# A two-block transformer kernel: the norm between sublayers spreads its mean from token sums and moves its multiplies to ScalarE

## The edit

- The mean is taken from per-token sums (one matmul column), scaled on VectorE and then spread over the partitions by two matmuls with the identity; before, it was summed with a matrix of ones over all 256 tokens. The sum of squares leaves its chunk 6 to TensorE.
- VectorE now subtracts the mean and multiplies by the inverse deviation in place (`z`, in five pieces: one, one, two, two, two chunks). ScalarE applies gain and bias twice, once into `H_hi` and once into `hf`; VectorE subtracts the two for `H_lo`, two chunks at a time.
- `z` is then already normalised, so the pass over it ahead of `ax` (two multiplies of 128x1024) and the copy of the inverse deviation are gone.
- In the opening TensorE takes the matmuls with `H_lo` one pair of chunks after those with `H_hi`.
- MLA opens with two blocks like the others. Its third block is rounded ahead of the first evacuation, and the sum of squares of the first latent is taken in the third block.
- The last boundary (`ln_last`) keeps its form in a function of its own.

```diff
-    "ln": dict(z_ready=8, zsum=6, squared=8, sqsum=6, ln_tok=1, ln_sum=1, ln_var=1, var=1, std=1, inv=1, rstd=1, centred=4, rstd_out=1, mod_hi=1, mod_lo=1, mod_row=1, mod_turn=1, mod_sum=1, hf=8, h_hi=8, h_lo=8, ax_ready=1),
+    "ln": dict(z_ready=8, zsum=6, squared=8, sqsum=5, ln_tok=1, ln_mean=1, ln_sum=1, ln_var=1, var=1, std=1, inv=1, rstd=1, centred=5, unit_ready=5,
+               mod_hi=1, mod_lo=1, mod_row=1, mod_turn=1, mod_sum=1, hf=4, h_hi=8, h_lo=4, ax_ready=1),
...
-                    for c in range(DC):
-                        act.wait_ge(s["hf"], n["hf"] + c + 1)
-                        nc.scalar.activation(H_hi[:, c, :], hf[:, c, :], ACT.Identity, bias=B1[:, c:c + 1]).then_inc(s["h_hi"], 1)
-                    act.wait_ge(s["rstd"], n["rstd"] + 1)
-                    copy(std[:, 1, :], ps[:, 5, S:2 * S]).then_inc(s["rstd_out"], 1)
+                    for q in range(4):
+                        for c in (2 * q, 2 * q + 1):
+                            act.wait_ge(s["unit_ready"], n["unit_ready"] + (c + 1 if q == 0 else q + 2))
+                            nc.scalar.activation(H_hi[:, c, :], z[:, c, :], ACT.Identity, bias=B1[:, c:c + 1], scale=G1[:, c:c + 1]).then_inc(s["h_hi"], 1)
+                        for c in (2 * q, 2 * q + 1):
+                            i = nc.scalar.activation(hf[:, c, :], z[:, c, :], ACT.Identity, bias=B1[:, c:c + 1], scale=G1[:, c:c + 1])
+                        i.then_inc(s["hf"], 1)
 
...
+                convert(kv.b - 1)
                 latent(0, 2)
-                convert(kv.b - 1)
+                latent(1, 2)
                 latent_std(0, KVR)
-                latent(1, 2)
...
+                mean, rstd = ps[:, 4, S:2 * S], ps[:, 5, S:2 * S]
+
+                def span(x, i):
+
+                    return (x[:, i, :], 1) if i < 2 else (x[:, 2 * i - 2:2 * i, :], 2)
+
+                def centre(i):
+                    if i == 0:
+                        dve.wait_ge(s["ln_sum"], n["ln_sum"] + 1)
+                        dve.wait_ge(s["z_ready"], n["z_ready"] + DC)
+                        dve.wait_ge(s["squared"], n["squared"] + DC)
+                    x, m = span(z, i)
+                    tt(x, x, mean if m == 1 else mean.unsqueeze(1).to_broadcast([P, 2, S]), ALU.subtract).then_inc(s["centred"], 1)
+
+                def scale(i):
+                    dve.wait_ge(s["centred"], n["centred"] + i + 1)
+                    x, m = span(z, i)
+                    tt(x, x, rstd if m == 1 else rstd.unsqueeze(1).to_broadcast([P, 2, S]), ALU.mult).then_inc(s["unit_ready"], 1)
+
+                def low(q):
+                    dve.wait_ge(s["hf"], n["hf"] + q + 1)
+                    r = slice(2 * q, 2 * q + 2)
+                    tt(H_lo[:, r, :], hf[:, r, :], H_hi[:, r, :].bitcast(F32), ALU.subtract).then_inc(s["h_lo"], 1)
+
+                gated(st, n, g, 0), gated(st, n, g, 1), zsum(n, 1), sqsum(n, 1)
+                convert_open(st, 0)
+                gated(st, n, g, 2), gated(st, n, g, 3), zsum(n, 2), zsum(n, 3), sqsum(n, 2), sqsum(n, 3)
+                gated(st, n, g, 4), gated(st, n, g, 5), zsum(n, 4), zsum(n, 5)
+                gated(st, n, g, 6), zsum(n, 6), sqsum(n, 4), gated(st, n, g, 7), sqsum(n, 5)
+                dve.wait_ge(s["ln_tok"], n["ln_tok"] + 1)
+                ts(tiny[:, 32:34], ps[:, 4, 0:2], 1.0 / D, None, ALU.mult).then_inc(s["ln_mean"], 1)
+                dve.wait_ge(s["ln_mean"], n["ln_mean"] + 1)
+                link(tt(tiny[:, 34:36], tiny[:, 32:34], tiny[:, 32:34], ALU.mult))
+                dve.wait_ge(s["ln_var"], n["ln_var"] + 1)
+                link(stt(tiny[:, 36:38], ps[:, 5, 0:2], 1.0 / D, tiny[:, 34:36], ALU.mult, ALU.subtract))
+                ts(tiny[:, 36:38], tiny[:, 36:38], 0.0, None, ALU.max).then_inc(s["var"], 1)
+                centre(0)
+                dve.wait_ge(s["std"], n["std"] + 1)
+                nc.vector.reciprocal(tiny[:, 40:42], tiny[:, 38:40]).then_inc(s["inv"], 1)
+                coefficients(sub + 1, n)
+                dve.wait_ge(s["rstd"], n["rstd"] + 1)
+                scale(0), centre(1), scale(1), centre(2), scale(2), low(0), centre(3), scale(3)
+                convert_open(st, 1)
+                low(1), centre(4), scale(4), low(2), low(3)
+
...
-                def full(c):
-                    dve.wait_ge(s["centred"], n["centred"] + c // 2 + 1)
-                    stt(hf[:, c, :], z[:, c, :], G1[:, c:c + 1], rstd, ALU.mult, ALU.mult).then_inc(s["hf"], 1)
-
-                def low(c):
-                    dve.wait_ge(s["h_hi"], n["h_hi"] + c + 1)
-                    stt(H_lo[:, c, :], hf[:, c, :], B1[:, c:c + 1], H_hi[:, c, :].bitcast(F32), ALU.add, ALU.subtract).then_inc(s["h_lo"], 1)
-
...
-                    full(0), full(1), centre(2), low(0), full(2), low(1), full(3), low(2), centre(3), full(4), low(3)
-                    convert_open(st, 1)
-                    for c in range(5, DC):
-                        full(c), low(c - 1)
-                    low(DC - 1)
-                    return
...
-                dve.wait_ge(s["rstd_out"], ln.n["rstd_out"] + 1)
-                rstd = std[:, 1, :].unsqueeze(1).to_broadcast([P, 4, S])
-                for h in range(2):
-                    r = slice(4 * h, 4 * h + 4)
-                    i = tt(z[:, r, :], z[:, r, :], rstd, ALU.mult)
-                link(i)
+                dve.wait_ge(s["unit_ready"], ln.n["unit_ready"] + 5)
                 gates(sub + 1, ln.n)
                 residual(LNA[:, 0, 8 * sub:8 * sub + 8], LNA[:, 1, 8 * sub:8 * sub + 8])
...
-                for k in range(DC):
-                    pe.wait_ge(s["h_hi"], st.n["h_hi"] - st.parts + k * st.parts // DC + 1)
+
+                def rounded(k):
+                    pe.wait_ge(s["h_hi"], st.n["h_hi"] - st.parts[0] + k * st.parts[0] // DC + 1)
                     if k == DC // 2:
                         wait_split(g.b + 1, 0)
                     for i in range(2):
@@ -1847,6 +1867,8 @@
                             for w in (whi, wlo):
                                 pe.matmul(ps[:, bank(g.p + i) + c, 0:S], w[(g.b + i) % RAW][:, r], H_hi[:, k, :],
                                           start=k == 0 and w is whi, stop=False)
+
+                def remainder(k):
                     whole(st, k)
                     for i in range(2):
                         for c in range(2):
@@ -1854,6 +1876,12 @@
                             m = pe.matmul(ps[:, bank(g.p + i) + c, 0:S], whi[(g.b + i) % RAW][:, r], H_lo[:, k, :], start=False, stop=k == DC - 1)
                             if k == DC - 1:
                                 m.then_inc(products, 1)
+
+                for q in range(5):
+                    if q < 4:
+                        rounded(2 * q), rounded(2 * q + 1)
+                    if q:
+                        remainder(2 * q - 2), remainder(2 * q - 1)
 
...
+                pe.wait_ge(s["zsum"], n["zsum"] + 6)
+                tokens(ps[:, 4, 0:2], acc[:, 0, :], start=True)
+                pe.wait_ge(s["z_ready"], n["z_ready"] + DC)
+                tokens(ps[:, 4, 0:2], z[:, 7, :], stop=True).then_inc(s["ln_tok"], 1)
+                pe.wait_ge(s["sqsum"], n["sqsum"] + 5)
+                tokens(ps[:, 5, 0:2], acc[:, 1, :], start=True)
+                pe.wait_ge(s["squared"], n["squared"] + DC - 1)
+                tokens(ps[:, 5, 0:2], sq[:, 6, :])
+                pe.wait_ge(s["squared"], n["squared"] + DC)
+                tokens(ps[:, 5, 0:2], sq[:, 7, :], stop=True).then_inc(s["ln_var"], 1)
+                pe.wait_ge(s["ln_mean"], n["ln_mean"] + 1)
+                over(ps[:, 4, S:2 * S], 32).then_inc(s["ln_sum"], 1)
+                pe.wait_ge(s["inv"], n["inv"] + 1)
+                over(ps[:, 5, S:2 * S], 40).then_inc(s["rstd"], 1)
+
...
-                columns(g, 0, H_hi, H_lo, first=st)
-                columns(g, 1, H_hi, H_lo, between=lambda: latent_sum(0, 0, 2))
-                columns(g, 2, H_hi, H_lo)
+                opening(st, g)
+                columns(g, 2, H_hi, H_lo, between=lambda: latent_sum(0, 0, 2))
```

More of the change, by code:

```diff
@@ L237, in __init__ @@
         self.free = [0, 0]
-        parts = opens = 0
+        parts = (0, 0)
+        opens = 0
         for name, *args in steps:
             st = Step(name, args, {k: self.total.get(k, 0) for k in SEMS})
-            parts = SIGNALS[name].get("h_lo", parts)
+            if "h_lo" in SIGNALS[name]:
+                parts = SIGNALS[name]["h_hi"], SIGNALS[name]["h_lo"]
             opens += name in ("ffn", "mla", "diff", "ssm", "hyb", "xatt")
@@ L1231, in dve_init, with gated, zsum, sqsum @@
                 gates(0, n)
+            def gated(st, n, g, c):
+                if c == 0:
+                    dve.wait_ge(s["ax_ready"], n["ax_ready"])
+                dve.wait_ge(products, ready(g, c))
+                stt(z[:, c, :], ybank(g, c), gw[:, c:c + 1], ax[:, c, :], ALU.mult, ALU.add).then_inc(s["z_ready"], 1)
+            def zsum(n, c):
```

(63 more changed lines are left out.)

## What the kernel has to compute

```python
def _layernorm(x, g, b):
    mu = jnp.mean(xf, axis=-1, keepdims=True)
    var = jnp.mean(jnp.square(xf - mu), axis=-1, keepdims=True)
    return ((xf - mu) * lax.rsqrt(var + LN_EPS) * g + b).astype(x.dtype)

def _swiglu(h, w_in, w_out):
    gate, up = jnp.split(h @ w_in, 2, axis=-1)
    return (jax.nn.silu(gate) * up) @ w_out

def _sublayer(x, fn, mod_j, g, b, weight):
    shift, scale, gate = mod_j[:, 0, None, :], mod_j[:, 1, None, :], mod_j[:, 2, None, :]
    y = fn(x * (1 + scale) + shift)
    return _layernorm(DEEPNORM_ALPHA * x + weight * gate * y, g, b)

# in each layer: mod = (silu(c) @ w_mod[i] + b_mod[i]), three rows for each sublayer
# MLA begins with
    cq, ckv, k_rope = jnp.split(h @ w_in, [MLA_Q_RANK, MLA_Q_RANK + MLA_KV_RANK], axis=-1)
    q = _rmsnorm(cq, q_norm_g) @ w_q_up
    kv = _rmsnorm(ckv, kv_norm_g) @ w_kv_up
```

## The kernel as it stood

| what | before |
| --- | --- |
| time, median of 3 runs | 3006.1 us (3005.63 to 3016.19) |
| span of the profiled execution | 3006.8 us |
| TensorE busy | 2719.2 us (90%) |
| VectorE busy | 1932.9 us (64%) |
| ScalarE busy | 1258.5 us (42%) |
| GpSimd busy | 1447.8 us (48%) |
| share of the chain that ended last | PE 66%, DVE 9%, POOL 6%, ACT 3% |
| granted TensorE clock, boundary into a feed-forward, 617.2 to 624.9 us | 0.67 |
| the same, first part of its opening, 624.9 to 630.0 us | 0.50 |
| the same, rest of its opening, 630.0 to 640.0 us | 1.00 |

### Its profile

One profiled execution on the slowest core, in us unless ns is written; L12 is line 12 of the kernel. 1 busy time (PEld: TensorE's weight loads), 2 busy tenths in 40 slices (PEclk: granted clock), 3 DMA queues, 4 the chain that ended last, 5 costly groups with the idle time before them and its releaser, 6 DMA issues.

```text
span 3006.8 us, 49670 instructions
## 1 busy us (share of the span) xinstructions
PE 2719.2 (90%) x20691; PEld 2600.9 (86%) x20691; DVE 1932.9 (64%) x2216; ACT 1258.5 (42%) x1431; POOL 1447.8 (48%) x1134
## 2 busy tenths in 40 slices
PE   3998789999985899999988999999779989789999
PEld 3998679999983899999985999999759989589998
DVE  6657867576558865766677665765776555684654
ACT  2444444444434444444455443444434433344443
POOL 0890849749577197494790098396380000000000
PEclk7999889999997899999988999999889989789999
DMA  7775548667663486676660487676535644134453
GB/s 276 255 255 170 187 144 276 234 206 256 220 207 118 142 267 234 211 256 219 218 218 1 161 266 245 205 263 224 173 132 178 203 147 141 56 113 140 142 182 124
DMA packets 357446, 576.23 MB, mean 192 GB/s; under 512 B 22271, under 2 KB 297914, under 8 KB 357178
## 3 DMA queue, kind: packets, MB, share of 16 engines
q1 hardware_dynamic: 357306, 574.29, 56.5%
HBM read 573.20 MB, written 1.05 MB: 191 GB/s over the span
## 4 chain that ended last, share of the span: by engine, by line
PE 66%; DVE 9%; POOL 6%; ACT 3%; issue 2%; DMA 1%; SPq 0%; POOLq 0%; DVEq 0%; ACTq 0%
PE ps L1795 55%; PE ps L1848 3%; POOL mod_acc L662 3%; POOL mod_w L657 2%; PE ps L1854 1%; DVE wlo L1110 1%; PE ps L2183 1%; ACT whi L700 1%; PE ps L1905 1%; DVE z L1263 1%; DMA raw<-in_diff_w_in_dram 1%; DVE z L1241 0%; PE ps L1998 0%; DVE z L1645 0%; DVE z L1524 0%
## 5 line engine op out<-in xcount | busy, mean ns | idle before, releaser
L1110 DVE TENSOR_TENSOR wlo<-raw,whi 128x2048 fp32r<-128x2048 f32 x387 | 969.5, 2508 | 627.9 <-ACT whi L700 626.7
L1795 PE MATMUL ps<-H_hi,whi 128*128 128x256 f32 x3840 | 1097.6, 286 | 41.3 <-issue 17.5
L1795 PE MATMUL ps<-H_lo,whi 128*128 128x256 f32 x3840 | 1092.5, 285 | 0.0
L1795 PE MATMUL ps<-H_hi,wlo 128*128 128x256 f32 x3840 | 1092.2, 284 | 0.0
L700 ACT ACTIVATE whi<-raw 128x2048 fp32r<-128x2048 f32 (+1 forms) x402 | 760.1, 1893 | 658.7 <-DMA raw<-in_ffn_w_in_dram 263.8
L662 POOL TENSOR_TENSOR mod_acc<-mod_acc,mod_w 128x512 f32<-128x512 f32 x450 | 802.6, 1811 | 0.0
L1795 PEld LDWEIGHTS ps<-H_hi,whi 128*128 128x128 f32 x3840 | 742.7, 193 | 48.2 <-issue 45.1
L1795 PEld LDWEIGHTS ps<-H_lo,whi 128*128 128x128 f32 x3840 | 742.8, 193 | 1.2 <-issue 1.0
L1795 PEld LDWEIGHTS ps<-H_hi,wlo 128*128 128x128 f32 x3840 | 742.5, 193 | 0.0
L1795 PE MATMUL ps<-A_hi,whi 128*128 (+1 forms) x1880 | 537.7, 286 | 21.2 <-DVE wlo L1110 21.2
L1795 PE MATMUL ps<-A_hi,wlo 128*128 (+1 forms) x1880 | 535.3, 285 | 0.0
(11 more groups left out here) (351 smaller groups left out, 2852.3 us busy)
## 6 DMA issues: line engine op xcount, KB each, us to landing
raw<-in_ffn_w_in_dram SPq DMA_DIRECT2D x176, 1024.0 KB, 5.5
mod_w<-in_w_mod_dram SPq DMA_DIRECT2D x180, 768.0 KB, 5.4
raw<-in_ffn_w_out_dram SPq DMA_DIRECT2D x88, 1024.0 KB, 4.9
raw<-in_w_gate_up_dram SPq DMA_DIRECT2D x22, 1024.0 KB, 5.1
raw<-in_ssm_w_in_dram SPq DMA_DIRECT2D x20, 1024.0 KB, 7.0
raw<-in_w_in_dram SPq DMA_DIRECT2D x14, 1024.0 KB, 5.0
raw<-in_diff_w_in_dram SPq DMA_DIRECT2D x12, 1024.0 KB, 7.6
raw<-in_w_down_dram SPq DMA_DIRECT2D x11, 1024.0 KB, 4.9
```

Of the source, the lines that this page charges most:

```text
L1110: tt(wlo[b % RAW][:, r], raw[b % RAW][:, r], whi[b % RAW][:, r].bitcast(F32), ALU.subtract).then_inc(w_lo, 1)
L1795: m = pe.matmul(out, l, r, start=first and i == 0, stop=last and i == 2, skip_group_check=rest)
```

## Expected

Most of the kernel was taken as bound by TensorE, the change acting only in eleven boundaries. Gains of 1 (feed-forwards) + 3.2 (differential attention, scan) + 5 (MLA), about 9 us, took 3006.1 to 2997 us, range 2986 to 3005.

## On the chip

New time over old: 0.9922, so faster.

| what | before | after |
| --- | --- | --- |
| time, median of 9 runs each, same session | 3005.63 us (2996.7 to 3016.19) | 2987.37 us (2972.1 to 2990.97) |
| ratio of after to before, 95% interval | | 0.9922 (0.9905 to 0.9939) |
| span of the profiled execution | 3006.8 us | 2983.5 us |
| TensorE busy | 2719.2 us | 2716.2 us |
| VectorE busy | 1932.9 us | 1895.9 us |

The account below looks back on a forecast made before the run.

Parts of the forecast that it names:

- Into a feed-forward little moves: Boundaries into seven feed-forwards: first product of the opening 0 to 0.3 us earlier, about 1 us in all.
- Replacing the mean: End of the mean in the boundaries: matmul with ones, 1.20 us, replaced by two spreading matmuls, 1.22 us.
- The remainders taken a pair later fill no hole: Opening into a feed-forward: TensorE already ran without a gap, so taking remainders a pair later fills no gap.
- MLA, about 2.5 us in each of two,: Two MLA sublayers: key and value product begins 2 to 3 us earlier, modulation loads follow; about 2.5 us each.
- Differential attention and the scan, 1.6 us each,: In these two mixers GpSimd's modulation and the loads behind it come forward, 1.6 us each.
- ScalarE's slack: Mixers: eight more multiplies of about 0.46 us fit between ScalarE's work; its next weight rounding only 0.6 us later.
- the removed pass: Mixers: the pass over z that goes is 2.28 us, a net 1.6 us after ScalarE's later weight rounding.

## Review

### Why the prediction was wrong

**Main cause.** About half of the 23 us is that the norm boundaries hand over to TensorE earlier: in all eleven together the first product of the next projection comes 10.2 us earlier after the last dense product (82.6 against 92.8 us), and the stretches into the seven feed-forwards became 10.6 us shorter. It begins with VectorE: two additions to the sum of squares that stood ahead of the last two gated residuals were moved behind them, and one more was left to TensorE, so in the nine boundaries that don't follow MLA the last residual starts 0.31 us after the last dense product and not 1.26 us; in all eleven that is 10.0 us. From the last residual to the first product it took as long as before, 6.74 against 6.76 us in the mean, so the new mean, the smaller first piece and the multiplies on ScalarE gave nothing there on balance. With the old order of the additions alone put back, the changed kernel took 2997.61 us, 0.996 of the time before instead of 0.9922, 11 us more; where its trace loses them is only in part followed (1.8 us at this place, with TensorE's clock higher in it). The gain can be kept only because VectorE's pass over `z` went as well: with just that pass put back the kernel took 3008.93 us, as much as before the change. The rest lies in the mixers: 7.1 us in the two MLA sublayers, 6.1 us in differential attention and the scan, about 1.5 us of these from their boundaries.

**The step that failed** is "Into a feed-forward little moves ... the first product of the opening should come 0 to 0.3 us earlier", which gave 1 us for the seven; they gave 10.6 us. It priced only what stands behind the last residual and gave the moved additions no term, as if the residual of chunk 6 waited for TensorE. The row of that residual has no wait in brackets; VectorE had worked through without a wait from the residual of chunk 4 on, which did wait for TensorE. In the nine boundaries whose opening had two blocks before, the first product came 8.6 us earlier in all (68.3 against 76.9 us after the last dense product), 0.96 us each in the mean; it was earlier in eight of the nine. The openings themselves took 1.4 us less in all.

**Replacing the mean** was priced as no gain, and that held: with the mean summed by the matrix of ones again the changed kernel took 2986.36 us against 2987.37 us (ratios 0.9927 and 0.9922).

**"The remainders taken a pair later fill no hole"** was right for the kernel before, and the wrong question. The new ScalarE order makes remainders in pairs and late; with the opening's old order put back the kernel took 2994.17 us, 0.9958 of the time before instead of 0.9922, 8 to 11 us lost. It is a repair of what the change itself brings.

**MLA, about 2.5 us in each of two,** was near in size and right in part of its mechanism. The two stretches lost 5.5 and 1.6 us, 7.1 against 5, and with MLA's start put back the kernel took 2989.93 us, 0.9941 instead of 0.9922, 6 us (the intervals overlap; its trace lost 5.2 us in the two sublayers). The second MLA's key and value product began 2.5 us earlier, as predicted, but the new start alone is worth 1.3 us of that: with it undone the product began 46.9 us after the modulation row (twelve matmuls near the end of the sublayer before), against 45.6 us after the change and 48.2 us before. The other half is open; the earlier boundary and the pass that went are both in it.

**Differential attention and the scan, 1.6 us each,** came to 1.7 and 4.4 us. The scan's GpSimd accumulation began 34.9 us after the modulation row and not 37.9, so 3.0 us earlier. That this is what shortened the scan is not shown: with the pass over `z` put back it began after nearly 41 us, and the scan was as short, 272.4 against 272.9 us, while differential attention became 4.8 us longer. The scan was 269 to 280 us long in the traces of eight kernels, so its 4.4 us are not settled.

**ScalarE's slack** was named but its price put at 0.6 us. The next weight rounding starts 8.7 us after the opening (624.68 - 615.94) and not 7.5 us (632.40 - 624.92), 1.2 us later. That is why the pass over `z`, harmless in a feed-forward before, costs when it returns: with it the gate product, which frees TensorE's banks, starts 20.1 us after the opening where it was 18.9 us before the change, and TensorE waits for it in ten places, 8.0 us in all. Six feed-forward bodies grew by 12.8 us together. So the removed pass had been credited in the mixers alone, while it carries the feed-forwards as well.

What each part lost when it alone was undone (11 us the order of the sums, 8 to 11 the opening's order, 6 MLA's start, 24 the pass, 0 the mean) adds to far more than 23: the opening's order and the missing pass pay for ScalarE's later results, which the change itself brings. The order of the sums alone in the kernel before gave 4 us (0.9986, 0.9972 to 0.9999), less than the 11 us it is worth in the changed kernel; what it needs beside it was not isolated.

### What to carry to other kernels

Before pricing what follows a wait, look whether there is a wait: a row with no releaser in brackets says that its engine came to it straight from its own earlier work, and reordering two adds there can be worth more than a cheaper formula. Where one engine is given more work and a second less, ask whether the second's old work would still fit behind the first's new finish. When several edits depend on each other, undo them one at a time from the finished kernel and don't add up the losses.

### What the runs showed of the hardware

The clock in a boundary is not fixed by the instructions. In the changed kernel's one trace the first spread of the mean took 0.69 to 0.82 us in three of the eleven boundaries and 1.13 to 1.20 us in the others, the same four matmul rows each time. The opening rose from the half clock to the full clock 3.3 to 3.8 us after its first product in four boundaries and 5.1 to 6.1 us after it in seven, and so its first 32 products take between 5.5 and 6.8 us in these two rows of the chain of waits:

```profile
1688.71 6.75 PE ps L1868 x32
...
1892.85 5.53 PE ps L1868 x32
```

At half clock such a product starts every 0.21 us, at full clock every 0.12 us, so one boundary moves by over a microsecond with no change in the program; a difference of that size in a single boundary says little. The Trainium skill, "TensorE: Matmul & The Clock Gate", Part 1, says that the activity window runs free of the kernel and that the same kernel therefore shows a varying number of slow matmuls. The trace agrees on the varying number, as above; the cause no run here shows.

ScalarE's activation on 128x256 took 507 ns with a per-partition bias (before) and 594 ns with a per-partition scale as well (after), 87 ns more, mean of 88 each. The Trainium skill, "ScalarE: Activation LUTs", in "What ACT_TABLE_LOAD costs", puts about 93 ns on each such operand; the trace agrees. The prediction took the old operation's 0.46 us for the new multiplies; a pair of them takes 1.08 us, not 0.91.
